# A router's one-hot products in three bfloat16 pieces, and an attention that reads its queries in place

## The chip, the cores and the metric

The kernel runs on one core of one Trainium2 chip. The metric is the device time of one execution in microseconds (us); the change is judged by the ratio of the two kernels' times.

## The reference

A transformer of two blocks on 512 tokens of width 1024, everything in float32. Two of its parts matter here. The first is the router of the mixture of experts at the end of the first block:

```python
def peer_layer(h, w_q, sub_keys, u_tab, v_tab):
    ...
    q = (hf @ w_q).reshape(T, PEER_HEADS, 2, PEER_DQ // 2)
    s = jnp.einsum('thpd,hpnd->thpn', q, sub_keys)
    sc, idx = lax.top_k(s, PEER_TOPK)                     # 8 heads, 2 x 16 of 128 keys
    cand = (sc[:, :, 0, :, None] + sc[:, :, 1, None, :]).reshape(...)
    cidx = (idx[:, :, 0, :, None] * PEER_NKEYS + idx[:, :, 1, None, :]).reshape(...)
    top_sc, pos = lax.top_k(cand, PEER_TOPK)
    eidx = jnp.take_along_axis(cidx, pos, axis=-1)        # 16 of 128 x 128 experts a head
    gate = jax.nn.softmax(top_sc, axis=-1)
    # y[t] = sum over the 8 x 16 chosen experts e of gate * gelu(u[e] . h[t]) * v[e]
```

The second is the differential attention of the second block's second layer, 8 head pairs of 2 x 64 channels with a bias that depends on the distance of key and query:

```python
    logits = jnp.einsum('bqhjd,bkhjd->bhjqk', q_blk, k) + bias[None]   # j = 0, 1: the two heads of a pair
    p = jax.nn.softmax(logits, axis=-1)
    a = p[:, :, 0] - lam_full * p[:, :, 1]
    return jnp.einsum('bhqk,bkhe->bqhe', a, v)
```

## The kernel before

All matrix products with weights run as **panels**: 128 columns of a weight matrix by its 1024 rows. SyncE (SP) loads them by DMA, 512 KB each, into a ring of four. For each panel ScalarE (ACT) copies the panel to `high_w` (L800, or L1077 during the mixture), which rounds it; GpSimd (POOL) forms the rest, `ring - high_w`, into `ring_r` (function `low`, L2012); and TensorE (PE) runs 8 x 3 matmuls of 128x512 (L379, L380, L381: high times high, high times low, low times high). PE waits for `lo_ready`, that is for POOL's rest, before a panel.

**The router.** The mixture of experts is evaluated densely: the gates of a token are laid out as a 128 x 128 table. This is done for four tiles `tt` of 128 tokens. A tile is 28 panels long on PE (they belong to the expert matrices, which are evaluated at the same time). Beside the first 12 panels VectorE (DVE) finds the top 16 keys, the 16 best pairs and the gates, which end in `slot` (token x 3 x 128: row index, column index, gate of each of 8 x 16 choices). PE transposes `slot` into a bank of PSUM (`slotP`, L595). Beside the other 16 panels the table of each token is made as a product over the 128 choices: a 128 x 128 matrix that has a one at the row index, `brng`, is the stationary operand, and one that has the gate at the column index, `arng`, the moving one (L605). Eight tokens go with a panel, in two **halves** of four (`par` 0 and 1), each with its own buffers in `st` and its own PSUM bank (6 or 7). For a half DVE waits until PE has used the buffers two halves ago (`gmm_done`), compares an iota with the indices (L1780, L1781) and multiplies the first comparison by the gates (L1782), all 128x512, and raises `hot_ready`. PE waits for `hot_ready` and for the bank (`g_evac`), ACT copies the bank to `gbuf` (L1101). POOL's one task here is `low`, one a panel.

**The second attention** comes 2,000 us later, after the projections to queries, keys and values (`qT`, `kT`, and by transposes `vtok`, all in the tensor `arena`). Beforehand POOL copies the queries and keys of a head pair (`stage_qk`, to `qs` and `ks` in `sq`) and its values (`stage_v`, to `vs`), two head pairs ahead. For each of the 8 head pairs there is a **round** (`round_b`) on PE, DVE and ACT: PE makes the 8 logits of the next pair (head `hh` 0 or 1, query tile `qt` 0 to 3, each 64 rows deep and 128x512, L679), the four products with the values of the last pair (`weighted`, L702), the transposes of this pair's probabilities (`turn`, L692, four of 128x128 for each `qt`) and the sums for the norm of the last pair (`bstat`, L720 and L722). The heads of a pair lie in rows 0 to 63 and 64 to 127 of `qT` and `kT`. DVE adds the bias (L1866) from `strip`, which ACT loads by DMA from `strips_dram`; ACT exponentiates (L1221), DVE combines the two heads, ACT copies the transposes out of PSUM (L1227). Each engine's order is written out in its own `round_b`.

Of the kernel before, what the change touches and what calls it, by code (L numbers as in the profile page):

```python
# [27 lines left out]
P = 128  # L28
# [91 lines left out]
def build(nc, panels, xT, cols, consts, lmask, keysT, oh, rel, blam, ada_rest, outT, gdram, adram, btab, strips_dram):  # L120
# [6 lines left out]
    with ctx:  # L127
# [90 lines left out]
        arng = st[:, 0:2, :].rearrange("p a (b c) -> p (a b) c", c=P)  # L218
        brng = st[:, 2:4, :].rearrange("p a (b c) -> p (a b) c", c=P)
# [4 lines left out]
        oneh = cand  # L224
        tops = sb("tops", [P, PEER_HEADS, TOPK])
# [14 lines left out]
        strip = view(20480, 2, STRIP)  # L240
        pt = view(22272, 2, TT, T)
        qs = sq[:, 3:5, :]
        ks = sq[:, 5:7, :]
# [54 lines left out]
        strip_in = [[sem(f"strip_in{s}{i}") for i in range(2)] for s in range(2)]  # L298
# [51 lines left out]
        def _(pe):  # L350
# [237 lines left out]
            for tt in range(TT):  # L588
# [58 lines left out]
            def attention(s, r, q_qkv, q_wo):  # L647
# [23 lines left out]
                def logit(n, par, hh, qt):  # L671

                    if qt == 0:
                        pe.wait_ge(a["staged"], n * 2 + 2 if s else n * 10 + (5 * hh + 5))
# [3 lines left out]
                    if s:  # L678
                        ins = t_.matmul(ps[:, qt, :], qs[own, par, qt * P:(qt + 1) * P], ks[own, par, :], start=True, stop=True)  # L679
                    else:  # L680
                        to = staged_0 if isinstance(n, int) and n == 0 else staged_in[par]
                        q2, k2, kl = to[hh], to[2 + hh], to[4]
                        t_.matmul(ps[:, qt, :], q2[:, qt * P:(qt + 1) * P], k2, start=True, stop=False)
                        ins = t_.matmul(ps[:, qt, :], q2[own, qt * P:(qt + 1) * P], kl[own, :], start=False, stop=True)  # L684
                    ins.then_inc(a["lg_done"], 1)
# [10 lines left out]
                def weighted(n, par, hh, u, kt):  # L696

                    if kt == 0:
                        pe.wait_ge(a["pt_ready"], u * 4 + 6)
                        pe.wait_ge(a["o_ready"], u * 1 + 1)  # L700
                        pe.wait_ge(a["v_staged"], n * 1 + 1)
                    ins = t_.matmul(ps[:, 6 + (hh if s == 0 else 0), :], vs[:, par, kt, :], pt[:, hh if s == 0 else par, kt, :],  # L702
# [23 lines left out]
                def round_b(n):  # L726

                    for e in range(2 * TT):
# [1492 lines left out]
```

## Time and profile before

| what | value |
|---|---|
| median of three runs | 3732.85 us (3732.74 to 3732.99) |
| the profiled execution | 3733.33 us, its span 3731.5 us |
| PE busy | 3605.7 us, 97% of the span |
| DVE busy | 2368.7 us, 63% |
| POOL busy | 1478.9 us, 40% |
| ACT busy | 1316.2 us, 35% |
| PE in the chain that ended last | 86% |
| of that the router's products (L605) | 3% |
| of that the second attention's products (L679, L702, L692) | 1% each |

The execution is read by stage, since the share of busy time is a mean: the panels alone make three quarters of the chain that ended last (L379, L380 and L381, 25% each). The median is 0.48 us under the profiled execution, and the span 1.83 us under it.

### The profile page before, as it was taken

Reading aid. Unit: us, or ns where it says so; the run is one execution under the profiler, and the core shown is the slowest. Engines: PE = TensorE matmul, PEld = TensorE weight load, DVE = VectorE, ACT = ScalarE, POOL = GpSimd, SP = SyncE. Lnnn points to the kernel's source line nnn. Section 1 sums busy time; section 2 is a strip of 40 time slices with the busy share of each in tenths; the row PEclk is TensorE's granted clock in tenths of the full one; section 3 lists DMA queues with packets and bytes.
Section 4 is the critical chain, followed back from the end, with each engine's and each line's share of the span. In section 5 each row is a group of like instructions: output and inputs, shape, how many; then the busy total and the mean of one; then the engine's idle time right before and its main releaser. Section 6 shows DMA issues by size and latency. Waiting matters only on the chain.

```text
span 3731.5 us, 48414 instructions
## 1 busy us (share of the span) xinstructions
PE 3605.7 (97%) x16366; PEld 2886.3 (77%) x16366; DVE 2368.7 (63%) x3686; ACT 1316.2 (35%) x1805; POOL 1478.9 (40%) x684
## 2 busy tenths in 40 slices
PE   6999999899999999999999999999999999999998
PEld 4777887788888888878888888765688887358886
DVE  5787897335667676268888887347674431658552
ACT  4554323334444444321211113246422232663221
POOL 2222443334343333344444444464244444124443
PEclk8999999999999999999999999999999999999999
DMA  5425322224555555676555553221122222112222
GB/s 207 153 96 191 119 92 83 91 88 129 161 167 166 168 177 158 210 235 200 200 191 192 190 188 113 91 80 50 62 96 96 98 95 99 62 49 94 99 96 85
DMA packets 267074, 486.58 MB, mean 130 GB/s; under 512 B 16769, under 2 KB 148225, under 8 KB 266657
## 3 DMA queue, kind: packets, MB, share of 16 engines
q1 hardware_dynamic: 90816, 304.12, 24.7%
q10 hardware_dynamic: 176132, 180.76, 14.9%
q8 instruction: 81, 1.33, 0.1%
q14 instruction: 45, 0.37, 0.0%
HBM read 415.48 MB, written 84.02 MB: 134 GB/s over the span
## 4 chain that ended last, share of the span: by engine, by line
PE 86%; DVE 5%; issue 4%; ACT 3%; DMA 1%; DVEq 0%; POOL 0%; SPq 0%; ACTq 0%; POOLq 0%
PE ps L379 25%; PE ps L381 25%; PE ps L380 25%; PE ps L605 3%; PE ps L702 1%; DVE ps L1664 1%; DMA ring<-panels 1%; PE ps L478 1%; PE ps L692 1%; PE ps L679 1%; PE ps L684 1%; ACT arena L1221 1%; PE ps L584 0%; DVE arena L1502 0%; PE ps L489 0%
## 5 line engine op out<-in xcount | busy, mean ns | idle before, releaser
L2012 POOL TENSOR_TENSOR ring_r<-ring,high_w 128x1024 fp32r<-128x1024 f32 x552 | 1364.4, 2473 | 2026.4 <-ACT high_w L800 1563.4
L379 PE MATMUL ps<-uT_r,high_w 128*128 128x512 f32 x2608 | 1034.8, 397 | 6.6 <-DVE part_x L1383 2.0
L381 PE MATMUL ps<-uT_r,ring_r 128*128 128x512 f32 x2608 | 1018.3, 390 | 0.0
L800 ACT ACTIVATE high_w<-ring 128x1024 fp32r<-128x1024 f32 x440 | 464.6, 1059 | 1214.4 <-PE ps L381 1050.3
L380 PE MATMUL ps<-sq_r,high_w 128*128 128x512 f32 x2032 | 791.2, 389 | 0.0
L380 PE MATMUL ps<-part,high_w 128*128 128x512 f32 x1840 | 718.5, 391 | 0.0
L379 PE MATMUL ps<-part,high_w 128*128 128x512 f32 x1664 | 652.2, 392 | 12.1 <-issue 5.1
L381 PE MATMUL ps<-part,ring_r 128*128 128x512 f32 x1664 | 649.5, 390 | 0.0
L379 PEld LDWEIGHTS ps<-uT_r,high_w 128*128 128x128 f32 x2608 | 491.6, 189 | 114.4 <-issue 9.7
L381 PEld LDWEIGHTS ps<-uT_r,ring_r 128*128 128x128 f32 x2608 | 491.0, 188 | 102.9
L380 PEld LDWEIGHTS ps<-sq_r,high_w 128*128 128x128 f32 x2032 | 381.8, 188 | 77.1 <-issue 1.0
L1372 DVE SCALAR_TENSOR_TENSOR part<-arena 128x512 fp32r<-128x512 f32 x192 | 430.6, 2243 | 6.6
L380 PEld LDWEIGHTS ps<-part,high_w 128*128 128x128 f32 x1840 | 347.1, 189 | 73.0 <-issue 1.5
L379 PEld LDWEIGHTS ps<-part,high_w 128*128 128x128 f32 x1664 | 313.5, 188 | 83.1 <-issue 10.8
L381 PEld LDWEIGHTS ps<-part,ring_r 128*128 128x128 f32 x1664 | 313.7, 189 | 65.5
L1718 DVE TENSOR_TENSOR hT<-ps,hT 128x512 f32<-128x512 f32 x80 | 55.3, 691 | 258.3 <-PE ps L381 258.2
L1780 DVE TENSOR_TENSOR st<-cst,ps 128x512 f32<-128x512 f32 x128 | 87.6, 685 | 206.2 <-PE ps L605 181.8
L1074 ACT ACTIVATE act_out<-ps 128x512 f32<-128x512 f32 x112 | 67.0, 598 | 402.6 <-PE ps L381 347.2
L380 PE MATMUL ps<-part_x,high_w 128*128 128x512 f32 x512 | 202.0, 394 | 0.0
L1373 DVE TENSOR_TENSOR part<-arena,part 128x512 fp32r<-128x512 f32 x192 | 187.1, 974 | 6.5
L1796 DVE TENSOR_TENSOR arena<-arena 128x512 f32<-128x512 f32 x192 | 139.3, 725 | 71.2 <-DMA arena<-gdram 68.6
L1715 DVE SCALAR_TENSOR_TENSOR hT<-ps,ada,hT 128x512 f32<-128x512 f32 x136 | 102.1, 751 | 125.5 <-PE ps L381 124.9
(328 smaller groups left out, 3801.2 us busy)
## 6 DMA issues: line engine op xcount, KB each, us to landing
ring<-panels SPq DMA_DIRECT2D x568, 512.0 KB, 3.4
gdram<-arena ACTq DMA_DIRECT2D x16, 2048.0 KB, 10.7
arena<-adram ACTq DMA_DIRECT2D x128, 256.0 KB, 2.7
adram<-act_out ACTq DMA_DIRECT2D x112, 256.0 KB, 3.8
arena<-gdram ACTq DMA_DIRECT2D x112, 256.0 KB, 4.8
arena<-ada_rest ACTq DMA_DIRECT2D x32, 512.0 KB, 4.5
strips_dram<-btab ACTq DMA_DIRECT2D x4, 3584.0 KB
arena<-strips_dram ACTq DMA_DIRECT2D x32, 448.0 KB, 3.3
```

Of the source, the lines that this page charges most:

```text
L379: t_.matmul(out, wh, xh, start=(k == 0), stop=False)
L380: t_.matmul(out, wh, xl, start=False, stop=False)
L381: last = t_.matmul(out, wl, xh, start=False, stop=(k == KT - 1))
L605: last = t_.matmul(ps[:, 6 + par, k * P:(k + 1) * P], brng[:, 4 * par + k, :], arng[:, 4 * par + k, :], start=True, stop=True)
L800: s_.activation(high_w[:, j % RING], ring[:, j % RING], ACT.Copy).then_inc(hi_ready, 1)
L1074: s_.activation(act_out[:, 0, :], ps[:, j, :], ACT.Gelu).then_inc(bank_free[j], 1)
L1372: S.done(v_.scalar_tensor_tensor(out=high, in0=src, scalar=1.0, in1=src, op0=ALU.mult, op1=ALU.max))
L1373: return v_.tensor_tensor(low, src, high, ALU.subtract)
L1715: ins = v_.scalar_tensor_tensor(out=hT[:, j, :], in0=ps[:, j % BANKS, :], scalar=ada[:, gain + j:gain + j + 1], in1=hT[:, j, :], op0=ALU.m ...
L1780: S.mark(v_.tensor_tensor(arng[:, four, :], keys, of_slots(0), ALU.is_equal))
L1796: S.done(v_.tensor_tensor(gel[:, j % 4, :], gel[:, j % 4, :], other, ALU.mult))
L2012: g_.tensor_tensor(ring_r[:, j], ring[:, j], high_w[:, j], ALU.subtract).then_inc(lo_ready, 1)
```

## The change

**Router.** The indices and the gates of a tile are copied from `slotP` to SBUF as bfloat16: an iota `keys_b`, the two indices `slot_b`, and the gate as three pieces `gate_b` whose sum is the float32 gate (cast, subtract, cast, subtract). The comparisons write bfloat16 one-hots (`is_a`, `is_b`), a third operation of 128x1536 multiplies `is_a` by the three pieces (`gated_a`), and PE runs for each token three bfloat16 products that add up in PSUM.

**Second attention.** `qT`, `kT` and `vtok` are read in place; POOL copies nothing. PE issues the logits in pairs, both heads of one `qt` one behind the other (`two_logits`), into banks 2`qt`+`hh` modulo 4, the weighted products two at a time, and the transposes of `qt` 0, then 1 and 2, then 3. DVE and ACT take the logits in the new order. The bias strips have two buffers (`strip_b`) and are loaded earlier, during the projections for the first pairs.

```diff
-        arng = st[:, 0:2, :].rearrange("p a (b c) -> p (a b) c", c=P)
-        brng = st[:, 2:4, :].rearrange("p a (b c) -> p (a b) c", c=P)
+        st_b = st[:].rearrange("p a b -> p (a b)").bitcast(BF16)
+        gated_a = st_b[:, 0:24 * P].rearrange("p (a g c) -> p a g c", g=3, c=P)
+        is_b = st_b[:, 24 * P:32 * P].rearrange("p (a c) -> p a c", c=P)
...
+        cand_b = cand.bitcast(BF16)
+        is_a = cand_b[:, 0:8 * P].rearrange("p (a c) -> p a c", c=P)
+        keys_b = cand_b[:, 8 * P:9 * P]
+        slot_b = cand_b[:, 9 * P:11 * P].rearrange("p (a c) -> p a c", c=P)
+        gate_b = cand_b[:, 11 * P:14 * P].rearrange("p (a c) -> p a c", c=P)
+        gate_left = cand[:, 8 * P:9 * P]
...
                             for k in range(4):
-                                last = t_.matmul(ps[:, 6 + par, k * P:(k + 1) * P], brng[:, 4 * par + k, :],
-                                                 arng[:, 4 * par + k, :], start=True, stop=True)
+                                token = 4 * par + k
+                                for piece in range(3):
+                                    last = t_.matmul(ps[:, 6 + par, k * P:(k + 1) * P], is_b[:, token, :],
+                                                     gated_a[:, token, piece, :], start=(piece == 0), stop=(piece == 2))
...
+                def two_logits(n, qt):
+
+                    if n or qt >= 2:
+                        pe.wait_ge(a["nm_ready"], 8 * n + 2 * qt - 2)
+                    for hh in range(2):
+                        own = slice(64 * hh, 64 * hh + 64)
+                        t_.matmul(ps[:, (2 * qt + hh) % BANKS, :], qT[own, n, qt * P:(qt + 1) * P], kT[own, n, :],
+                                  start=True, stop=True).then_inc(a["lg_done"], 1)
...
-                    for e in range(2 * TT):
+                    for p in range(TT):
                         if n + 1 < B_HEADS:
-                            logit(n + 1, (n + 1) % 2, e // TT, e % TT)
-                        if e < TT and n:
-                            weighted(n - 1, 1 - n % 2, 0, n - 1, e)
-                        if e >= TT - 1 and e < 2 * TT - 1:
-                            turn(n % 2, 0, n, e - TT + 1)
+                            two_logits(n + 1, p)
+                        if p < 2 and n:
+                            weighted(n - 1, 1 - n % 2, 0, n - 1, 2 * p)
+                            weighted(n - 1, 1 - n % 2, 0, n - 1, 2 * p + 1)
+                        for qt in ((), (0,), (1, 2), (3,))[p]:
+                            turn(n % 2, 0, n, qt)
...
                 slotP = ps[:, 4, 0:3 * P].rearrange("p (a b) -> p a b", a=3)
+                S.mark(v_.tensor_copy(keys_b, iota))
+                S.mark(v_.tensor_copy(slot_b, slotP[:, 0:2, :]))
+                S.done(v_.tensor_copy(gate_b[:, 0, :], slotP[:, 2, :]))
+                S.done(v_.tensor_tensor(gate_left, slotP[:, 2, :], gate_b[:, 0, :], ALU.subtract))
+                S.done(v_.tensor_copy(gate_b[:, 1, :], gate_left))
+                S.done(v_.tensor_tensor(gate_b[:, 2, :], gate_left, gate_b[:, 1, :], ALU.subtract))
...
-                            return slotP[:, n, bass.ds(i * 8 + 4 * par, 4)].unsqueeze(2).broadcast_to([P, 4, P])
-
-                        keys = iota.unsqueeze(1).broadcast_to([P, 4, P])
-                        S.mark(v_.tensor_tensor(arng[:, four, :], keys, of_slots(0), ALU.is_equal))
-                        S.done(v_.tensor_tensor(brng[:, four, :], keys, of_slots(1), ALU.is_equal))
-                        v_.tensor_tensor(arng[:, four, :], arng[:, four, :], of_slots(2), ALU.mult).then_inc(hot_ready, 1)
+                            return slot_b[:, n, now].unsqueeze(2).broadcast_to([P, 4, P])
+
+                        keys = keys_b.unsqueeze(1).broadcast_to([P, 4, P])
+                        S.mark(v_.tensor_tensor(is_a[:, four, :], keys, of_slots(0), ALU.is_equal))
+                        S.done(v_.tensor_tensor(is_b[:, four, :], keys, of_slots(1), ALU.is_equal))
+                        pieces = gate_b[:, :, now].rearrange("p g t -> p t g")
+                        v_.tensor_tensor(gated_a[:, four], is_a[:, four].unsqueeze(2).broadcast_to([P, 4, 3, P]),
+                                         pieces.unsqueeze(3).broadcast_to([P, 4, 3, P]), ALU.mult).then_inc(hot_ready, 1)
...
-                for n in range(2):
-                    stage_qk(a, n)
-                    stage_v(a, n)
...
-                for u in (6, 7):
+                for u in range(B_HEADS):
                     low_b(a, u)
```

On DVE, at the start of a tile's 16 panels, this is the order before (`cst` holds the iota, `ps` is PSUM; the ISA rows are the sequencer's and compute addresses):

```order
L1768 TENSOR_TENSOR slot<-slot,gsum 128x128
L112 UNCONDITIONAL_BRANCH
L112 ISA
L1780 ISA
L1780 TENSOR_TENSOR st<-cst,ps 128x512
L1781 ISA
L1781 TENSOR_TENSOR st<-cst,ps 128x512
L94 ISA
L1782 ISA
L1782 TENSOR_TENSOR st<-st,ps 128x512
```

And this is the changed kernel's at the same place:

```order
L1793 CAST arena<-cst 128x128
L1794 CAST arena<-ps 128x256
L1795 CAST arena<-ps 128x128
L1796 TENSOR_TENSOR arena<-ps,arena 128x128
L1797 CAST arena<-arena 128x128
L1798 TENSOR_TENSOR arena<-arena 128x128
...
L1810 TENSOR_TENSOR arena<-arena 128x512
L1811 ISA
L1811 TENSOR_TENSOR st<-arena 128x512
L94 ISA
L1813 ISA
L1813 TENSOR_TENSOR st<-arena 128x1536
```

Six operations a tile are new, the three operations of a half no longer read PSUM, and the third is three times as long.

On PE a half of the router's products is this row before:

```order
L605 MATMUL ps<-st 128x128 x4
```

and this one in the changed kernel, twelve instructions for four tokens:

```order
L613 MATMUL ps<-st 128x128 x12
```

PE's order in a round of the second attention before begins with the alternation of a logit and a weighted product, of which the last pair is shown here, and goes on so:

```order
L679 MATMUL ps<-sq 128x512
L702 MATMUL ps<-arena 128x512
L692 MATMUL ps<-cst,arena 128x128 x4
L679 MATMUL ps<-sq 128x512
L692 MATMUL ps<-cst,arena 128x128 x4
L679 MATMUL ps<-sq 128x512
L692 MATMUL ps<-cst,arena 128x128 x4
L679 MATMUL ps<-sq 128x512
L692 MATMUL ps<-cst,arena 128x128 x4
L679 MATMUL ps<-sq 128x512
L720 MATMUL ps<-sq,ones 128x512
L722 MATMUL ps<-cst,zeps 128x128 x4
```

A whole round in the changed kernel is this (L697 the logits, L716 the weighted products, L705 the transposes):

```order
L697 MATMUL ps<-arena 128x512 x2
L716 MATMUL ps<-arena 128x512 x2
L697 MATMUL ps<-arena 128x512 x2
L716 MATMUL ps<-arena 128x512 x2
L705 MATMUL ps<-cst,arena 128x128 x4
L697 MATMUL ps<-arena 128x512 x2
L705 MATMUL ps<-cst,arena 128x128 x8
L697 MATMUL ps<-arena 128x512 x2
L705 MATMUL ps<-cst,arena 128x128 x4
L735 MATMUL ps<-sq,ones 128x512
L737 MATMUL ps<-cst,zeps 128x128 x4
```

The same matmuls remain; PE changes between logits and other products 7 times in a round, 15 times before.

## Rows read from the trace of the kernel before

**Rows 1.** The page, busy time, share and instructions of each engine.

```profile
PE 3605.7 (97%) x16366; PEld 2886.3 (77%) x16366; DVE 2368.7 (63%) x3686; ACT 1316.2 (35%) x1805; POOL 1478.9 (40%) x684
```

**Rows 2.** Chain of waits, router tile 2: start, length, instructions; first and last of 16.

```profile
885.65 1.78 PE ps L605 x16
892.89 1.78 PE ps L605 x16
...
994.25 1.78 PE ps L605 x16
```

**Rows 3.** Windows: one router tile's panels, one attention round (length, engines' busy, clock, DMA).

```profile
core 0: us, PE busy (x) PEld busy (x) DVE busy (x) ACT busy (x) POOL busy (x), PEclk, DMA share, GB/s
885.00:1002.00 117.00, 117.00 (x646) 101.61 (x645) 66.95 (x141) 56.57 (x65) 38.59 (x16) 1.00 0.39 117
3246.57:3264.14 17.57, 16.82 (x51) 6.65 (x50) 11.87 (x28) 13.39 (x28) 3.32 (x5) 1.00 0.17 53
```

**Rows 4.** Timeline of one router panel: start, length, what, in brackets idle before.

```profile
885.49 1.95 PE L605 MATMUL ps<-st 128*128 128x128 f32 x16
886.71 0.69 DVE L1780 TENSOR_TENSOR st<-cst,ps 128x512 f32<-128x512 f32 x1 [2.04 <-PE ps L605]
887.31 0.68 DVE L1781 TENSOR_TENSOR st<-cst,ps 128x512 f32<-128x512 f32 x1
887.39 2.42 POOL L2012 TENSOR_TENSOR ring_r<-ring,high_w 128x1024 fp32r<-128x1024 f32 x1 [3.48 <-ACT high_w L1077]
888.13 0.69 DVE L1782 TENSOR_TENSOR st<-st,ps 128x512 f32<-128x512 f32 x1
888.74 0.68 DVE L1780 TENSOR_TENSOR st<-cst,ps 128x512 f32<-128x512 f32 x1
```

**Rows 5.** Two lines in all, DVE: ns least, median, most; first and last start.

```profile
L1566 DVE TENSOR_SCALAR arena<-arena x8: 426/1444/2466, 70.8 to 341.5; 128x512 f32<-128x512 f32 x8
...
L1742 DVE TENSOR_TENSOR arena<-arena x4: 2291/2292/2294, 826.1 to 1380.7; 128x2048 f32<-128x2048 f32 x4
```

**Rows 6.** Timeline around a DVE operation that reads two SBUF tensors, beside POOL.

```profile
1903.73 0.69 DVE L1372 SCALAR_TENSOR_TENSOR part<-arena 128x512 fp32r<-128x512 f32 x1
...
1909.00 2.39 POOL L2012 TENSOR_TENSOR ring_r<-ring,high_w 128x1024 fp32r<-128x1024 f32 x1 [1.42 <-ACT high_w L800]
1909.17 2.77 DVE L1372 SCALAR_TENSOR_TENSOR part<-arena 128x512 fp32r<-128x512 f32 x1
```

**Rows 7.** DVE's timeline between two router tiles, top of the keys to first one-hot.

```profile
992.12 0.28 DVE L1728 MAX8 arena<-arena 128x8 f32<-128x128 f32 x1
...
1056.02 0.29 DVE L1768 TENSOR_TENSOR slot<-slot,gsum 128x128 f32<-128x128 f32 x1
1062.01 0.69 DVE L1780 TENSOR_TENSOR st<-cst,ps 128x512 f32<-128x512 f32 x1 [5.70 <-PE ps L595]
```

**Rows 8.** PE's timeline at and in a round of the second attention, and its end.

```profile
3246.57 1.05 PE L722 MATMUL ps<-cst,zeps 128*128 128x128 f32 x8
3247.55 1.12 PE L679 MATMUL ps<-sq 64*128 64x512 f32 x2
3248.61 1.13 PE L702 MATMUL ps<-arena 128*128 128x512 f32 x2
3249.66 1.12 PE L679 MATMUL ps<-sq 64*128 64x512 f32 x2
...
3255.89 0.60 PE L692 MATMUL ps<-cst,arena 128*128 128x128 f32 x4
...
3259.93 0.63 PE L692 MATMUL ps<-cst,arena 128*128 128x128 f32 x4 [0.75 <-ACT arena L1227]
...
3263.19 1.13 PE L720 MATMUL ps<-sq,ones 128*128 128x512 f32 x2
...
3311.52 3.60 PE L702 MATMUL ps<-arena 128*128 128x512 f32 x8
```

**Rows 9.** PE's timeline at the second attention's start.

```profile
3179.40 3.67 PE L679 MATMUL ps<-sq 64*128 64x512 f32 x8
3183.85 1.11 PE L692 MATMUL ps<-cst,arena 128*128 128x128 f32 x4 [0.79 <-DVE arena L1901]
3184.89 2.07 PE L679 MATMUL ps<-sq 64*128 64x512 f32 x2
```

**Rows 10.** PE's first logit, timeline cut at 3172.5 us.

```profile
3172.38 0.66 PE L679 MATMUL ps<-sq 64*128 64x512 f32 x1 [3.33 <-POOL sq L2081]
```

**Rows 11.** Windows of L679 alone: length, PE busy (records), PEld busy, clock.

```profile
3174.60:3177.10 2.50, 2.50 (x7) 1.58 (x7) 0.51 0.00 0
```

**Rows 12.** Windows, the second attention's first round, columns as in Rows 3.

```profile
3185.00:3202.00 17.00, 17.00 (x32) 5.71 (x32) 9.26 (x27) 8.58 (x23) 0.00 (x0) 0.63 0.18 54
```

More of the change, by code:

```diff
@@ L297, in build @@
         hid_ready = [sem(f"hid_ready{i}") for i in range(3)]
-        strip_in = [[sem(f"strip_in{s}{i}") for i in range(2)] for s in range(2)]
+        strip_in = [[sem(f"strip_in{s}{i}") for i in range(2 + 2 * s)] for s in range(2)]
         att = []
@@ L677, in logit @@
                     own = slice(64 * hh, 64 * hh + 64)
[L678 to L685, printed above, removed]
+                    to = staged_0 if isinstance(n, int) and n == 0 else staged_in[par]
+                    q2, k2, kl = to[hh], to[2 + hh], to[4]
+                    t_.matmul(ps[:, qt, :], q2[:, qt * P:(qt + 1) * P], k2, start=True, stop=False)
+                    t_.matmul(ps[:, qt, :], q2[own, qt * P:(qt + 1) * P], kl[own, :], start=False, stop=True).then_inc(a["lg_done"], 1)
+                def two_logits(n, qt):
[5 more added lines that the diff above has]
+                                  start=True, stop=True).then_inc(a["lg_done"], 1)
                 def turn(par, src, u, qt):
@@ L758, in attention @@
                 else:
-                    for hh in range(2):
-                        for qt in range(TT):
-                            logit(0, 0, hh, qt)
+                    for qt in range(TT):
+                        two_logits(0, qt)
                     for n in range(B_HEADS):
@@ L1207, in attention @@
                         root(RS_NORM[3], 4)
+                    if j == 2:
+                        if s == 0:
+                            act.wait_ge(strips_out, 64)
+                        strips(0, 0)
+                        strips(1, 1)
                     if j > 16:
@@ L1267, in round_b @@
                         if more:
-                            exp(n + 1, (n + 1) % 2, e // TT, e % TT)
-                            if e % TT == TT - 1 and n + 2 < B_HEADS:
-                                strips(2 * n + 4 + e // TT, e // TT)
+                            exp(n + 1, (n + 1) % 2, e % 2, e // 2, e)
+                            if e >= 6 and n + 3 < B_HEADS:
+                                strips(2 * n + 6 + e % 2, e % 2)
                         if e == 1 and n >= 2:
@@ L1290, in quarters @@
                         strips(i * 4 + (c + 3), (c + 1) % 2)
-                strips(0, 0)
-                strips(1, 1)
                 for b in range(BANKS):
@@ L1318, in attention @@
                 else:
-                    exps(0, 0, 0)
-                    exps(0, 0, 1)
+                    strips(2, 0)
+                    strips(3, 1)
+                    for e in range(2 * TT):
+                        exp(0, 0, e % 2, e // 2, e)
+                    strips(4, 0)
+                    strips(5, 1)
                     for n in range(B_HEADS):
@@ L1971, in attention @@
                 else:
-                    for hh in range(2):
-                        strip_wait(0, hh)
-                        for qt in range(TT):
-                            unit(0, 0, hh, qt)
+                    for e in range(2 * TT):
+                        if e < 2:
+                            strip_wait(0, e)
+                        unit(0, 0, e % 2, e // 2, e)
                     for n in range(B_HEADS):
```

66 lines of the change are left out of this document (27 added, 39 removed).

## The prediction

> **What bounds the kernel now.** The page comes first: PE is busy for 97% of the span, the other engines for 35 to 63% [rows 1]. Such shares say little of one stage, so the two stages of the change are read apart.
>
> In the router the chain of waits shows the same product group L605 every 7.24 us (892.89 - 885.65), 1.78 us long [rows 2]; the rest, 5.46 us, is a panel's 24 matmuls, 227 ns each. PE is busy in all of the 117.00 us, its clock full; DVE works 66.95 us of them [rows 3]. In the timeline DVE idles 2.04 us before a half, until PE has read the old one-hots, and POOL, with one operation a panel, waits 3.48 us for ACT [rows 4]. So the router is bound by PE alone, and DVE has room.
>
> In the second attention a round is 17.57 us with PE busy for 16.82 and ACT for 13.39 [rows 3]; the timeline shows PE alternating, some 1.05 us from one start to the next, with a single wait of 0.75 us for ACT in the rows [rows 8]. PE bounds it, with ACT not far behind.
>
> **Router: PE's part.** Sixteen records of fp32 products took 1.78 us a panel, 111 ns each; 24 bfloat16 products come in their place. None stands in this trace. The lower bound is one pass at the rate of the panel's matmuls: 128 of 512 columns in 227 ns is 57 ns, so 24 take 1.37 us. The upper bound is the fp32 record's 111 ns: 2.66 us. PE's panel becomes 6.83 to 8.12 us. I take 60 ns (6.9 us), since the panel matmuls too load new weights each time and keep their rate.
>
> **Router: DVE's part.** Of a half, from start to start: 0.60 us for the first comparison, 0.82 for the second (with the wait for its write), 0.61 for the third [rows 4]. The comparisons keep 512 elements. The third grows to 1536: 2048 elements took 2.292 us [rows 5] and 512 took 0.69, so 1.043 ns an element, and 1024 more are 1.07 us: 1.68. A half is 3.10 us, a panel 6.20. No row has a 16-bit operand; I take the float32 rate, as each operation has an operand in which one element is repeated 128 times, which leaves little to fetch in pairs. The other end is twice the rate: a one-operand operation of 512 elements took 0.43 us [rows 5] where two operands take 0.69, that is half the element time of 0.53 less; halved in all three, the half would be 0.33 + 0.55 + 0.88 = 1.76 us.
>
> The Trainium skill bears on this in "Vector Engine (DVE) Microarchitecture Reference", section 5.1, Performance modes: with two operands of 2 bytes the engine can give two results per cycle, but with one of them reading one element 16 times it ran at one per cycle on trn2. No run here shows it yet. By that rule the half is 3.10 us; by the bare dtype it would be 1.76.
>
> **Router: DVE against POOL.** This is the step that decides. Before, every operation of the half read `slotP` or other PSUM on one side, and those were not held up: L1782 took 0.69 us inside POOL's 2.42 [rows 4]. Where DVE reads two SBUF tensors, it is different: L1372 takes 0.69 us alone, but 2.77 us when it starts 0.17 us after POOL's `low`, and ends 0.55 us after POOL's end (1909.17 + 2.77 against 1909.00 + 2.39) [rows 6]. It did not work while POOL did, and lost 2.08 us. The changed operations read `keys_b`, `slot_b`, `is_a` and `gate_b`, all in `arena`: two SBUF operands each. POOL has 16 `low` in the window, 38.59 us, 2.41 each [rows 3], one a panel. Since DVE will hardly pause, every one meets a DVE operation. I take 2.08 us a panel; the ends are 0 (no hold for 16-bit) and 2.41. DVE's panel is then 6.20 + 2.08 = 8.28 us against PE's 6.9: DVE becomes the bound.
>
> What follows: PE waits about 1.4 us a panel for `hot_ready`. Behind it on PE stands only the next panel, and ACT's copies and POOL wait for that. POOL's wait for DVE is covered by its 3.48 us of idle time.
>
> Per tile, from DVE's first operation: before, 1062.01 to the end of the tile's last L605. Sixteen panels are 16 x 7.24 = 115.8 us, of which the first's 24 matmuls run from 1061.4, so about 115.4. After: six preparatory operations, 0.29 us for 128 elements [rows 7], with waits for writes 2.1 us; 32 x 3.10 = 99.2; 16 x 2.08 = 33.3; a last half's products and the panel's end 1.2. Sum 135.8 us, 20.4 more; four tiles **+81.6 us**. Without the hold: PE's 16 x 6.9, less than before by 5.4 a tile.
>
> The top-16 search behind it stays hidden: from 992.12 to 1056.31 is 64.2 us, and DVE then idled 5.70 us for the slots' transposes [rows 7]. DVE now starts it some 3 us nearer to PE's end, which leaves about 2. If that cover went, each us would cost 4.
>
> **Second attention.** PE's round: switching is what made one logit cost 1.05 us [rows 8]; in a run of eight records a logit is 0.92 (3.67 / 4, [rows 9]), four weighted products are 3.60, a turn about 0.55, `bstat` about 1.95 [rows 8]. Whether the two heads of a pair run at once, in rows 0 to 63 and 64 to 127 of the array, is shown in a short stretch at half clock: 7 logit records in 2.50 us, 0.36 each [rows 11], where a logit of two records elsewhere at that clock takes 2.07 us, about 1.0 each [rows 9]. So a pair costs about one logit, 0.96, four 3.84; the round 3.84 + 3.60 + 2.2 + 1.95 = 11.6 us. If pairs don't overlap, it is 15.3.
>
> The other engines keep their work: ACT 13.39 us, DVE 11.87 [rows 3]. ACT is the next bound, and it waits in each round where a head's logits are not ready. Between 13.39 (no wait) and 17.57 (nothing gained) I take 15.0. Six full rounds at 2.57 less are 15.4 us. PE's 3.33 us before the first logit, waiting for POOL's copy [rows 10], go, since the copies are gone; what is late next is the strips, loaded long before. And the first logits ran at half clock after that wait [rows 11]: 2 us. Sum **-20.7 us**. The ends: -30 with ACT at 13.39 throughout (6 x 4.18 and the 5.3), and +10 if the clock is at half for two rounds and nothing is gained elsewhere: 11.6 us of PE becomes 23.2, 5.6 over 17.57. The first round shows that this can be: PE had waited 0.79 us, and the granted clock was 0.63 [rows 9, 12].
>
> The copies of strips, 32 as before, only start earlier, beside panels whose DMA share in the router was 0.39 [rows 3]; I count nothing. If that cover went, a panel's load would be late once.
>
> **Sum.** 3733.3 + 81.6 - 20.7 = 3794.2 in the profiled execution; the median stands 0.5 us lower: **3794 us**, slower by 1.6%.
>
> **Rivals.**
> *PE stays the bound in the router*, because 16-bit operations run at twice the rate (DVE 3.52 + 2.08 = 5.60 a panel) or because POOL doesn't hold them (6.20). Both are under PE's 6.83. The router then gains 64 x (7.24 - 6.83) = 26 us at 57 ns a product, and the whole is 3733 - 26 - 21 = 3686 us; at 111 ns it loses 56, and it is 3768. It decides at 24 x r + 5.46 = 7.24 + (20.7 - 7.5) / 64: under about 82 ns the kernel is faster by more than 0.2%. Against the hold not applying: the rows show it for two SBUF operands at any start. For the rate: an operand repeated element by element. I give both together 0.12, of which 0.09 are faster by over 0.2%.
> In that case the Trainium skill's "TensorE: Matmul & The Clock Gate", Back-to-back issue gap, which has 81 ns for a 128-column product that loads its weights, would make 24 x 81 = 1.94 us and take away the gain in the router; the panel's rows here go the other way.
> *The hold is there, and PE's clock falls too.* PE, which now waits 1.4 us a panel, drops to the lower of its two levels, 1.2 of 2.4 GHz, as at the attention's start after waits of 3.33 and 0.79 us [rows 9, 10, 12]. A panel at half clock takes at least 2 x 6.83 = 13.7 us, 5.4 over 8.28; in a quarter of 64 panels that is 86 us: 3880. Against it: the round's wait of 0.75 us left the clock at 1.00 [rows 3, 8]. 0.07.
> My case, DVE the bound through the hold: 0.81.
>
> **Range and chances.** The measurement of this kernel tells 0.2%, 7.5 us, from no change. My case alone runs from 3785 (attention -30) to 3825 (attention +10); a hold of 2.41 us adds 21 to the forecast, and one of 1.5 takes off 37, to 3748 with the attention at its best. The range **3750 to 3830** leaves out the rival with PE bound at most of its prices (0.10) and the clock's (0.07). Faster 0.10, same 0.02, slower 0.88.
>
> **What would show it.** In the changed kernel: the group of three bfloat16 operations on DVE with L1813 near 1.76 us free and some 3.8 when it meets `low`; the router's period at 8.3 us, with PE's idle time before L613 ended by L1813; DVE busy nearly throughout these four stretches; POOL's `low` ending about 2.3 us after a DVE operation. In the attention rounds of 15 us, no wait for POOL, ACT close to full. Wrong would be: L1813 near 0.96 us, DVE operations that run inside POOL's without delay, or a granted clock well under 1.00 in the router.

## The result, and the profile after

| | time | ratio to before |
|---|---|---|
| before, median of 4 | 3732.80 us | |
| forecast | 3794 us (3750 to 3830) | 1.016 |
| changed, median of 4 | 3814.74 us (3811.86 to 3819.49) | 1.0221 (1.0203 to 1.0239) |

The change makes the kernel slower, in the direction and nearly by the amount forecast; 81.9 us instead of 61. The first profiled execution of the changed kernel was disturbed (PE at a granted clock of 0.574 from end to end, 5801 us) and is left out of the ratio; the rows below are from a second one, the first experiment's.

The page's first part of the changed kernel, to be read against [rows 1]:

```profile
PE 3567.6 (94%) x16878; PEld 2850.1 (75%) x16878; DVE 2657.1 (70%) x3710; ACT 1319.9 (35%) x1805; POOL 1471.4 (39%) x660
```

PE works 38 us less than before and the kernel takes 82 longer: PE waits for something new. DVE works 288 us more. The timeline of DVE, POOL and PE in the router's steady panels shows for what:

```profile
944.80 2.49 POOL L2046 TENSOR_TENSOR ring_r<-ring,high_w 128x1024 fp32r<-128x1024 f32 x1 [5.92 <-ACT high_w L1092]
944.95 2.88 DVE L1810 TENSOR_TENSOR arena<-arena 128x512 bf16<-128x512 bf16 x1
945.09 0.84 PE L613 MATMUL ps<-st 128*128 128x128 bf16 x12 [1.34 <-DVE st L1813]
947.76 0.68 DVE L1811 TENSOR_TENSOR st<-arena 128x512 bf16<-128x512 bf16 x1
948.59 1.76 DVE L1813 TENSOR_TENSOR st<-arena 128x1536 bf16<-128x1536 bf16 x1
950.26 0.69 DVE L1810 TENSOR_TENSOR arena<-arena 128x512 bf16<-128x512 bf16 x1
...
953.20 2.51 POOL L2046 TENSOR_TENSOR ring_r<-ring,high_w 128x1024 fp32r<-128x1024 f32 x1 [5.91 <-ACT high_w L1092]
953.37 2.88 DVE L1810 TENSOR_TENSOR arena<-arena 128x512 bf16<-128x512 bf16 x1
```

DVE hardly pauses. A half that nobody disturbs takes 950.26 to 953.37, 3.11 us, where 3.10 was forecast; L1813 takes 1.76 us. Once a panel L1810 starts just behind POOL's operation and takes 2.88 us instead of 0.68: 2.20 us of hold (the time that DVE's operation loses to POOL's), where 2.08 was taken. The period is 953.20 - 944.80 = 8.40 us (8.28 forecast, 7.24 before). In the windows of four such panels DVE is busy 32.50 of 33.64 us and PE 28.23, at full clock:

```profile
936.69:970.33 33.64, 28.23 (x192) 22.95 (x193) 32.50 (x25) 14.38 (x17) 9.99 (x5) 1.00 0.32 94
```

Between two tiles the timeline shows what was not forecast. [Rows 7] had DVE idle for 5.70 us here, with the search long done:

```profile
1077.75 2.39 POOL L2046 TENSOR_TENSOR ring_r<-ring,high_w 128x1024 fp32r<-128x1024 f32 x1
1077.82 4.47 DVE L1779 TENSOR_TENSOR arena<-piu,cst 128x2048 f32<-128x2048 f32 x1
...
1087.29 0.31 ACT L1108 ACTIVATE slot<-slot 128x128 f32<-128x128 f32 x1 [7.46 <-DVE slot L1786]
...
1088.54 0.55 PE L601 MATMUL ps<-cst,slot 128*128 128x128 f32 x3 [1.57 <-DVE slot L1790]
...
1090.54 2.52 POOL L2046 TENSOR_TENSOR ring_r<-ring,high_w 128x1024 fp32r<-128x1024 f32 x1 [10.40 <-ACT high_w L1092]
1091.14 2.47 DVE L1810 TENSOR_TENSOR arena<-arena 128x512 bf16<-128x512 bf16 x1 [0.34 <-DVE arena L1798]
...
1093.24 2.59 POOL L2046 TENSOR_TENSOR ring_r<-ring,high_w 128x1024 fp32r<-128x1024 f32 x1 [0.18 <-ACT high_w L1092]
1093.53 2.85 DVE L1811 TENSOR_TENSOR st<-arena 128x512 bf16<-128x512 bf16 x1
...
1096.34 2.34 POOL L2046 TENSOR_TENSOR ring_r<-ring,high_w 128x1024 fp32r<-128x1024 f32 x1 [0.51 <-ACT high_w L1092]
1096.52 3.77 DVE L1813 TENSOR_TENSOR st<-arena 128x1536 bf16<-128x1536 bf16 x1
...
1100.35 1.46 PE L613 MATMUL ps<-st 128*128 128x128 bf16 x12 [5.75 <-DVE st L1813]
```

The search also has operations that read SBUF twice. In this tile's search one of them was held before (4.37 us instead of 2.29); now two are, L1779 with 4.47 us among them, and the cast of the key indices takes 1.78 us instead of 0.29. PE waits 1.57 us for the slots. ACT, which does its work in a written order, stands 7.46 us before the slots' exponential (L1108; 0.95 us in the kernel before), with panels to copy behind it; POOL, idle for 10.40 us, then has three operations to do in a row, and each of them holds one of the first half's three. PE waits 5.75 us for the first product, and behind this wait PE's granted clock is at its lower level, 1.2 of 2.4 GHz:

```profile
1099.70:1106.40 6.70, 4.41 (x28) 3.86 (x29) 6.41 (x7) 2.11 (x2) 0.00 (x0) 0.50 0.01 2
```

The twelve products take 1.46 us there instead of 0.84, the panel behind them 6.4 us instead of 5.46, and a little later DVE in its turn waits 2.48 us for PE (3.74 and 2.83 in the next two tiles). The other three tiles show the like, with 7 to 10 us at the lower level.

In the second attention PE's timeline, round by round, answers to [rows 8]:

```profile
3307.62 1.05 PE L737 MATMUL ps<-cst,zeps 128*128 128x128 f32 x8
3308.60 1.13 PE L697 MATMUL ps<-arena 64*128 64x512 f32 x4
3309.66 1.98 PE L716 MATMUL ps<-arena 128*128 128x512 f32 x4
...
3319.22 0.63 PE L705 MATMUL ps<-cst,arena 128*128 128x128 f32 x4 [2.52 <-ACT arena L1247]
...
3322.19 1.05 PE L737 MATMUL ps<-cst,zeps 128*128 128x128 f32 x8
```

A round is 3322.19 - 3307.62 = 14.57 us (17.57 before). Two logits, four records, take 1.06 us from start to start, as much as one did before. PE now waits 2.52 us for ACT, in this round and in each of the others; that ACT would bound it was forecast. The other rounds took 15.84, 14.94, 15.88 and 14.89 us, 15.2 in the mean with this one. Two windows, each from a round's first logit to the next round's, show that the longer one has a lower granted clock:

```profile
3308.60:3323.18 14.58, 12.06 (x52) 5.64 (x51) 11.61 (x28) 12.88 (x27) 0.80 (x1) 1.00 0.20 61
3323.18:3339.37 16.19, 13.67 (x51) 6.70 (x50) 11.61 (x28) 14.25 (x30) 1.73 (x2) 0.89 0.25 84
```

### The profile page after: what moved, and what is told of

Same layout as the page of the kernel before. It is cut to its first block, busy times and chain, and to the rows that moved or that the text cites. A ratio compares the mean times of both kernels' runs of the same rounds, so it can differ in the third digit from the quotient of the medians.

```text
span 5799.7 us, 49419 instructions
## 1 busy us (share of the span) xinstructions
PE 5712.9 (99%) x16878; PEld 3386.4 (58%) x16878; DVE 2642.7 (46%) x3710; ACT 1316.3 (23%) x1805; POOL 1442.7 (25%) x660
## 4 chain that ended last, share of the span: by engine, by line
PE 97%; DVE 2%; issue 1%; ACT 1%; DMA 0%; POOL 0%; DVEq 0%; ACTq 0%; POOLq 0%
PE ps L387 28%; PE ps L385 28%; PE ps L386 28%; PE ps L716 3%; PE ps L613 2%; PE ps L484 2%; PE ps L705 1%; PE ps L697 1%; PE ps L495 1%; PE ps L689 0%; PE ps L590 0%; PE ps L414 0%; PE ps L688 0%; PE ps L448 0%; PE ps L501 0%
## 5 line engine op out<-in xcount | busy, mean ns | idle before, releaser
L385 PE MATMUL ps<-uT_r,high_w 128*128 128x512 f32 x2608 | 1490.7, 572 | 3.0 <-DVE part_x L1405 2.0
L387 PE MATMUL ps<-uT_r,ring_r 128*128 128x512 f32 x2608 | 1469.9, 564 | 0.0
L386 PE MATMUL ps<-sq_r,high_w 128*128 128x512 f32 x2032 | 1133.4, 558 | 0.0
L386 PE MATMUL ps<-part,high_w 128*128 128x512 f32 x1840 | 1030.0, 560 | 0.0
L385 PE MATMUL ps<-part,high_w 128*128 128x512 f32 x1664 | 929.4, 559 | 4.3 <-DVE part L2002 2.6
L387 PE MATMUL ps<-part,ring_r 128*128 128x512 f32 x1664 | 926.3, 557 | 0.0
L386 PEld LDWEIGHTS ps<-part,high_w 128*128 128x128 f32 x1840 | 398.4, 217 | 285.0 <-issue 156.1
L385 PEld LDWEIGHTS ps<-part,high_w 128*128 128x128 f32 x1664 | 357.4, 215 | 262.1 <-issue 140.2
L1394 DVE SCALAR_TENSOR_TENSOR part<-arena 128x512 fp32r<-128x512 f32 x192 | 505.5, 2633 | 6.6
L386 PE MATMUL ps<-part_x,high_w 128*128 128x512 f32 x512 | 295.5, 577 | 0.0
L1089 ACT ACTIVATE act_out<-ps 128x512 f32<-128x512 f32 x112 | 66.9, 597 | 872.7 <-PE ps L387 872.7
L1813 DVE TENSOR_TENSOR st<-arena 128x1536 bf16<-128x1536 bf16 x128 | 225.0, 1758 | 18.3 <-DVE st L1811 0.2
L1811 DVE TENSOR_TENSOR st<-arena 128x512 bf16<-128x512 bf16 x128 | 218.9, 1710 | 0.0
```

Of the source, the lines that this page charges most:

```text
L385: t_.matmul(out, wh, xh, start=(k == 0), stop=False)
L386: t_.matmul(out, wh, xl, start=False, stop=False)
L387: last = t_.matmul(out, wl, xh, start=False, stop=(k == KT - 1))
L1394: S.done(v_.scalar_tensor_tensor(out=high, in0=src, scalar=1.0, in1=src, op0=ALU.mult, op1=ALU.max))
L1811: S.done(v_.tensor_tensor(is_b[:, four, :], keys, of_slots(1), ALU.is_equal))
L1813: v_.tensor_tensor(gated_a[:, four], is_a[:, four].unsqueeze(2).broadcast_to([P, 4, 3, P]), pieces.unsqueeze(3).broadcast_to([P, 4, 3, P]) ...
```

## The experiments

Each was timed in three or more rounds beside the kernel before.

| experiment | time, us | ratio (interval) |
|---|---|---|
| 1 changed, again | 3814.47 | 1.0215 (1.0198 to 1.0232) |
| 2 attention alone | 3708.92 | 0.9931 (0.9914 to 0.9948) |
| 3 router alone | 3845.48 | 1.0295 (1.0277 to 1.0312) |
| 4 one-hots' operands in PSUM | 3708.87 | 0.9931 (0.9914 to 0.9947) |
| 5 two pieces | 3743.91 | 1.0032 (1.0019 to 1.0044) |
| 6 hold alone | 3737.49 | 1.0012 (1.0002 to 1.0021) |
| 7 in place, unpaired | 3734.79 | 1.0000 (0.9990 to 1.0009) |
| 8 operands in PSUM, search repaired | 3684.32 | 0.9873 (0.9857 to 0.9890) |
| 9 changed, search repaired | 3798.76 | 1.0181 (1.0164 to 1.0198) |
| 10 pairs in the same rows | 3712.48 | 0.9949 (0.9932 to 0.9966) |

**1. The changed kernel again.** No edit.

> The changed kernel once more, for a profile at full clock. Theory A (DVE, held up once a panel by GpSimd, bounds the router): the group of the router's products comes every 8.3 us, PE waits there 1.4 us a panel, DVE's L1811 or L1813 last some 2.1 us longer when they meet GpSimd's operation, and the attention's rounds are 15 us. Theory B (the router costs no more than that, but the attention gives nothing): the same router, rounds of 17.5 us. Theory C (PE's products or its clock are the cost): PE is without waits in the router, at a period well over 8.3 us or a granted clock under 0.9 there. Time 3812 to 3820 us.

The rows above: theory A holds in the period, the held operations and the rounds. C falls for the steady panels, where PE's clock was 1.00; it was lower only at the tiles' starts.

**2 and 3. Each half alone.** The router's or the attention's lines of the diff are undone.

> The change of the second attention alone, with the router of before. Theory A: 3712 us (3733 - 21). Theory B: 3733 us, no gain. If the difference of 20 us between the measured 3815 and the forecast 3794 is the router's, 3712 or less; if it is the attention's, 3733.

> The change of the router alone, with the attention of before. Theory A: 3815 us if only the router's 82 us were right, 3835 if the attention gains its 21 us and the router costs 102. Theory B: 3815 us. The two parts should add up to the whole change within 3 us, as they are 1700 us apart.

The attention alone gains 23.7 us (20.7 forecast), so B falls, and the whole surplus is the router's: 112.8 us alone, 105.6 beside the new attention, 81.6 forecast. The halves add up to 89 us, not to 82; the executions of one of these kernels differ by up to 9 us among themselves (3839.78 to 3848.48 here), and in the four traces, which give 5.6 us, the router itself costs the same either way (108.4 and 108.8 us, from the first transposes of the slots to the last product). Of the rest, 4.4 us lie ahead of the router and between it and the second attention, in stages that neither half changes, and 0.9 in the attention; what set them there was not followed.

**4. One operand of each one-hot operation in PSUM.** It does the same work on DVE and PE, with float32 for the operands in PSUM and for the iota.

```diff
-                S.mark(v_.tensor_copy(slot_b, slotP[:, 0:2, :]))
...
+                pieceP = ps[:, 5, 0:3 * P].rearrange("p (a b) -> p a b", a=3)
+                S.mark(v_.tensor_copy(pieceP[:, 0, :], slotP[:, 2, :]))
...
-                            return slot_b[:, n, now].unsqueeze(2).broadcast_to([P, 4, P])
+                            return slotP[:, n, now].unsqueeze(2).broadcast_to([P, 4, P])
...
-                        pieces = gate_b[:, :, now].rearrange("p g t -> p t g")
+                        pieces = pieceP[:, :, now].rearrange("p g t -> p t g")
```

> The changed kernel, but each of the three operations of a half reads one operand from PSUM: the indices from the transposed slots as before, the gate's parts from a free PSUM bank, so that GpSimd should hold none of them up. PE's 24 bfloat16 products a panel and DVE's 6.2 us a panel stay. Theory A: DVE is done in 6.2 us, PE bounds the router again at 6.8 to 7.0 us a panel, and the whole is 3680 to 3710 us, under the time of before. Theory C (the products or the clock cost it): no better than the changed kernel, 3790 us or more. In between, at 6.2 us plus some wait of DVE's, 3720 to 3760 us.

Its timeline shows L1812 and L1814 inside POOL's operation at their free lengths, and DVE waiting for PE again, 0.62 us a panel:

```profile
915.39 0.69 DVE L1811 TENSOR_TENSOR arena<-cst,ps 128x512 bf16<-128x512 f32 x1 [0.62 <-PE ps L613]
916.00 0.68 DVE L1812 TENSOR_TENSOR st<-cst,ps 128x512 bf16<-128x512 f32 x1
916.28 2.42 POOL L2047 TENSOR_TENSOR ring_r<-ring,high_w 128x1024 fp32r<-128x1024 f32 x1 [4.49 <-ACT high_w L1092]
916.82 1.75 DVE L1814 TENSOR_TENSOR st<-arena,ps 128x1536 bf16<-128x1536 bf16 x1
```

The chain of waits is PE's, with this group every 6.90 us (907.65 - 900.75):

```profile
900.75 1.36 PE ps L613 x24
907.65 1.36 PE ps L613 x24
```

So a bfloat16 product costs 1.36 / 24 = 57 ns, the lower bound of the forecast's range. All 105.6 us go, at one stroke: 3708.87 is the time of experiment 2. That the operands are float32 now is not the reason, since experiment 6 shows float32 operations held as well. POOL's three operations in a row behind 10.40 us of idle time are still there at a tile's start, and hold nothing. But the 22 us that 64 panels of 6.90 instead of 7.24 should give don't show. In the trace some 20 of them are lost at the tiles: PE waits some 1.57 us for the search before three of the four, and in such a tile 2.14 us for the second half, since DVE has no head start; in the first tile it waits 2.01 and 2.25 us; and in two tiles the clock is at its lower level for 3 us.

**5. A shorter third operation.** The products and pieces are two for each token.

```diff
-                                for piece in range(3):
+                                for piece in range(2):
...
-                        pieces = gate_b[:, :, now].rearrange("p g t -> p t g")
+                        pieces = gate_b[:, 0:2, now].rearrange("p g t -> p t g")
```

> The changed kernel with two of the gate's three pieces (the last piece, the smallest, is left out of the gates): DVE's third operation is 128x1024 instead of 128x1536, PE makes 16 products a panel. Theory A (DVE's work plus one hold a panel set the period): a half is 3.10 - 0.53 = 2.57 us, a panel 2 x 2.57 + 2.20 = 7.34 us, still over PE's 5.46 + 16 x 0.057 = 6.37; 64 x 1.07 = 68 us less than the changed kernel, 3746 us. If the time were lost at the tiles' starts and in the search alone, and not in the steady panels, it would stay at 3805 us or more; if the length of the third operation did not matter because GpSimd sets the pace, too.

3743.91 us, 71 less (68 expected): the length of DVE's operation is paid. The timeline of one panel:

```profile
1120.95 2.66 POOL L2046 TENSOR_TENSOR ring_r<-ring,high_w 128x1024 fp32r<-128x1024 f32 x1 [4.47 <-ACT high_w L1092]
1121.47 3.21 DVE L1813 TENSOR_TENSOR st<-arena 128x1024 bf16<-128x1024 bf16 x1
...
1126.03 1.22 DVE L1813 TENSOR_TENSOR st<-arena 128x1024 bf16<-128x1024 bf16 x1
...
1128.06 2.67 POOL L2046 TENSOR_TENSOR ring_r<-ring,high_w 128x1024 fp32r<-128x1024 f32 x1 [4.46 <-ACT high_w L1092]
```

The period is 7.11 us (1128.06 - 1120.95), 1.29 less than in the changed kernel, where the two shorter operations make 1.08; the hold, 1.99 us (3.21 - 1.22), is shorter as well. 64 such panels would be 83 us; part of that is lost again at the tiles' starts, where DVE waits 4.21 us for PE in the second tile (2.48 in the changed kernel). The 71 us are near the expected 68 with two errors that partly cancel.

**6. The hold without the longer operation.** The old float32 router, with the slots in SBUF.

```diff
+                S.done(v_.tensor_copy(slotT[:], ps[:, 4, 0:3 * P].rearrange("p (a b) -> p a b", a=3)))
...
-                            return slotP[:, n, bass.ds(i * 8 + 4 * par, 4)].unsqueeze(2).broadcast_to([P, 4, P])
+                            return slotT[:, n, bass.ds(i * 8 + 4 * par, 4)].unsqueeze(2).broadcast_to([P, 4, P])
```

> The attention of the change with the router of before, but the transposed slots are copied to SBUF once a tile, so that all three float32 operations of a half read SBUF alone and GpSimd can hold them. Theory A: each panel loses 2.2 us on DVE, 2 x 2.03 + 2.20 = 6.26 us, which is under PE's 7.24, so that the time stays at the 3709 us of the attention alone, plus 1 to 3 us a tile for the copy and the start: 3710 to 3722 us. Rival (the hold costs its 2.2 us a panel whatever DVE's room): 3709 + 141 = 3850 us.

A miss: 3737.49, 29 us over the attention alone, neither the 1 to 13 of A nor the rival's 141. The chain shows A right in the steady panels, 7.24 us with PE as the bound:

```profile
910.26 1.78 PE ps L610 x16
917.50 1.78 PE ps L610 x16
```

The 29 us lie at the starts of the tiles. Three of them are 8.2 us longer than before, PE needs 1.35 us more up to the transposes of each, and the first loses 1.3. It is the same burst as in the changed kernel:

```profile
1067.41 2.43 POOL L2033 TENSOR_TENSOR ring_r<-ring,high_w 128x1024 fp32r<-128x1024 f32 x1 [8.07 <-ACT high_w L1089]
1067.49 2.89 DVE L1800 TENSOR_TENSOR st<-cst,slotT 128x512 f32<-128x512 f32 x1
...
1070.31 2.36 POOL L2033 TENSOR_TENSOR ring_r<-ring,high_w 128x1024 fp32r<-128x1024 f32 x1 [0.47 <-ACT high_w L1089]
1070.53 2.69 DVE L1801 TENSOR_TENSOR st<-st,slotT 128x512 f32<-128x512 f32 x1
...
1073.28 1.16 PE L610 MATMUL ps<-st 128*128 128x128 f32 x8 [1.83 <-DVE st L1801]
...
1077.47 2.08 PE L610 MATMUL ps<-st 128*128 128x128 f32 x8 [3.03 <-DVE st L1801]
```

PE waits 1.83 and 3.03 us, and the x8 record then takes 2.08 us instead of 1.16: the granted clock is 0.50 from 1076.4 us on, for 6.8 us. From the slots' transposes to the last product this tile took 124.5 us, 116.4 before; the waits are 4.9 us of the 8.2, and the clock is the likely rest.

**7. In place, but in the old order.** The kernel before without `stage_qk` and `stage_v` in the second attention; `logit` and `weighted` read `qT`, `kT` and `vtok`.

```diff
-                        ins = t_.matmul(ps[:, qt, :], qs[own, par, qt * P:(qt + 1) * P], ks[own, par, :], start=True, stop=True)
+                        ins = t_.matmul(ps[:, qt, :], qT[own, n, qt * P:(qt + 1) * P], kT[own, n, :], start=True, stop=True)
```

> The kernel before, whose second attention reads queries, keys and values in place and has no copies, but keeps the old order of logits, transposes and strips. Theory A (PE's changes of operation and the pairs bring the shorter rounds, the missing copies only the start): rounds stay at 17.5 us, 3 to 6 us less, 3727 to 3730 us. Rival (reading in place is what brings the gain): rounds of 15 us, 3709 us.

The rounds stay at 17.5 us, as A has it, but the 3 to 6 us don't show (the interval leaves room for 3.7 at most). Its timeline at the start shows why:

```profile
3172.83 0.82 ACTq L1216 DMA_DIRECT2D arena<-strips_dram  x2
3173.48 14.03 PE L679 MATMUL ps<-arena 64*128 64x512 f32 x24 [0.69 <-ACT arena L1199]
3177.70 0.69 DVE L1867 CUSTOM_DVE_ANT_0 arena<-ps,arena 128x512 f32<-128x512 f32 x1 [5.62 <-PE ps L679]
```

PE no longer waits for the copy (0.69 us, not 3.33), but DVE's first bias comes 4.87 us after the strip was asked for, and the first turn 15.1 us after the first logit instead of 11.5 [rows 9, 10]. From PE's last work before the attention, DVE's first bias comes after 4.9 us, and in the kernel before after 4.6: the copy had been hidden behind the strip. In the changed kernel, which loads the strips far earlier, DVE's first bias starts 1.3 us after the first logit.

**8. A better kernel.** Experiment 4, with the search's indices and iota in PSUM and the transposes of the slots in the middle of the twelfth panel.

```diff
-                S.done(v_.tensor_copy(ix16[:], ix16u[:]))
+                S.mark(v_.tensor_copy(ps[:, 5, 0:TOPK], iota[:, 0:TOPK]))
+                S.mark(v_.tensor_copy(hixP[0], hixu[:, :, 0, :]))
+                S.done(v_.tensor_copy(hixP[1], hixu[:, :, 1, :]))
...
+                panel(2 * Q_PEER + PER_TILE * tt + 2, 3, (uT_r, sq_r), unit=4, ks=range(0, 4))
                 pe.wait_ge(slot_ready, 3 * (tt + 1))
...
+                panel(2 * Q_PEER + PER_TILE * tt + 2, 3, (uT_r, sq_r), unit=4, ks=range(4, 8))
```

> The changed kernel with the operands in PSUM as in the fourth experiment, and two repairs to what that lost: the indices and the iota that the search compares are copied to PSUM too, so that GpSimd does not hold its 2048-element operations, and PE transposes the slots in the middle of the twelfth panel, 2.7 us earlier, so that DVE has a head start. Theory A: PE bounds all of the router at 6.89 us a panel, without idle time before the transposes (1.57 us before) and little at the first halves (2.1 before); 64 x 0.35 = 22 us less than the attention alone: 3687 us, 3684 to 3696. If the search is as long as before, or DVE is late at the first halves all the same: 3700 to 3709 us.

3684.32 us, 1.3% under the kernel before and 24.6 under experiment 2 (22 expected): now the 57 ns products pay. PE stands in its chain of waits with 6.89 us a panel, and the transposes start without a wait in all four tiles.

**9. The same repair on the changed kernel**, with its one-hots from SBUF.

> The changed kernel with its one-hots built from SBUF, as it is, and the two repairs of the eighth experiment: the search's indices and iota in PSUM, the slots' transposes in the middle of the twelfth panel. Theory A (the 20 us over the forecast are the search that is no longer hidden and the burst of GpSimd operations that it causes at a tile's start): the steady period stays at 8.4 us, PE's idle time before the transposes (1.57 us) and most of its 5.75 and 1.64 us before the first halves go, 5 to 7 us a tile, 3787 to 3795 us. Rival (the surplus is in the steady panels or in the clock): no more than 5 us less than the changed kernel, 3809 us or more.

3798.76 us, 15.7 less than the changed kernel (14.2 when each is set against its own runs of the kernel before) and 4 over the upper end expected. The search's wait is gone; the burst is not, although ACT now stands only 2.87 us before the exponential (17 of DVE's operations are held in three of the four tiles, as in the changed kernel, and PE waits 5.60 us once at the second tile's start). ACT's wait for the search is then not its only cause. The trace has two table loads of 1.28 us each on ACT there and a wait of 1.54 us for a DMA, ahead of its next copy; what each of them is worth was not tried.

**10. Both heads of a pair in the same rows**, in experiment 2.

```diff
-                        own = slice(64 * hh, 64 * hh + 64)
+                        own = slice(0, 64)
```

> The attention of the change with the router of before, but both logits of a pair read rows 0 to 63 (so the second head's logits are the first's), in the same order: the two can't use the array at the same time. Theory A (a pair runs at the price of one logit because its heads lie in different rows): a pair takes 1.9 to 2.1 us instead of 1.13, PE's round 3.4 to 4 us more; as PE waits 2.5 us for ScalarE in a round now, rounds of 15.5 to 17 us and 3712 to 3721 us. Rival (fewer changes of operation alone bring the gain): rounds of 15.2 us as with the pairs, 3709 us.

PE's timeline at the start of a round:

```profile
3203.35 1.98 PE L694 MATMUL ps<-arena 64*128 64x512 f32 x4
3205.26 1.98 PE L713 MATMUL ps<-arena 128*128 128x512 f32 x4
```

The window of this round:

```profile
3202.36:3217.94 15.58, 15.46 (x51) 7.10 (x50) 11.44 (x27) 11.44 (x24) 0.00 (x0) 1.00 0.15 55
```

And the windows of two rounds of experiment 2, whose pairs lie in different rows:

```profile
3199.80:3215.98 16.18, 13.66 (x51) 6.41 (x50) 11.82 (x30) 14.01 (x30) 1.27 (x1) 0.89 0.17 58
3231.95:3246.76 14.81, 12.29 (x51) 5.88 (x50) 11.40 (x27) 11.86 (x24) 0.06 (x1) 0.98 0.16 57
```

A pair takes 1.91 us from start to start, where it took 1.06 in different rows: the two heads did run at once. But the round is 15.58 us in all five rounds (15.3 was worked out for PE's part), because PE now works through what it waited for: its wait for ACT is 0.12 us a round instead of 2.52, and the granted clock is 1.00 throughout. Experiment 2, from which this kernel differs in the rows alone, has rounds of 16.18, 15.97, 14.82, 16.03 and 14.75 us, 15.55 in the mean, the three long ones at 0.89 to 0.91 of the clock. So running at once shortens a round where the clock is full (14.57 us in the changed kernel), but in the mean of experiment 2's rounds nothing of it is left, as three of them are longer at the lower clock. In the changed kernel two are, and the mean is 15.2. Of the 2.0 us that a round gains in experiment 2, running at once brings next to nothing. The 3.6 us between the two kernels' times are within the noise of the intervals; in the traces they lie ahead of these rounds and behind them.

## Why the prediction was right, point by point

**The step that decides** held: DVE's operations on two SBUF tensors lose 2.2 us to each of POOL's (2.08 taken), and with them DVE becomes the router's bound. Experiment 4 takes away the hold and with it the whole loss; 5 shows the operation's length paid; 6 shows that the hold alone, where DVE has room, costs nothing in a steady panel. One reading went too far, that the rows show the hold "at any start". [Rows 6] show one start. The trace of the kernel before has 200 of these operations (L1372): the 145 that began while POOL's ran took 2.76 to 2.93 us, and the 28 that began up to 0.68 us ahead of POOL's took 0.69, and it was POOL's operation that took longer, up to 2.95 us instead of 2.40:

```profile
1898.11 0.69 DVE L1372 SCALAR_TENSOR_TENSOR part<-arena 128x512 fp32r<-128x512 f32 x1
1898.13 2.92 POOL L2012 TENSOR_TENSOR ring_r<-ring,high_w 128x1024 fp32r<-128x1024 f32 x1 [3.08 <-ACT high_w L800]
```

For the sum this changed nothing, since DVE, with hardly a pause, has its next operation held.

**The rate of 16-bit operations** is the float32 rate: 1.76 us for 1536 elements and 0.68 for 512, 1.05 ns for each element more. The Trainium skill's "Vector Engine (DVE) Microarchitecture Reference", section 5.1, has one result per cycle for two 2-byte operands of which one repeats an element; the trace agrees.

**PE's products** cost 57 ns (60 taken). The Trainium skill's "TensorE: Matmul & The Clock Gate", Back-to-back issue gap, has 81 ns for such a stream; the trace differs, and the measurement decides. 57 ns lies under the 82 ns below which the rival had the kernel faster, and without the hold it is.

**The router's sum** was mis-sized: 105.6 us instead of 81.6. Two terms of it were off. A tile from DVE's first operation was to take 135.8 us and took 141.4 (the second tile, 1089.12 to 1230.52): 17 holds of 2.14 us instead of 16 of 2.08 are 3.1 us, and DVE's wait for PE after the burst at the tile's start is 2.5. The four tiles took 140.4, 141.4, 142.6 and 141.7 us. And "the top-16 search stays hidden, which leaves about 2" was wrong: the search took 67.9 us (1020.62 to 1088.48) instead of 64.2, 2.2 for one more held operation and 1.5 for the held cast, and from one tile's last product to the next transposes PE needed 66.9 us instead of 65.1. The 1.8 us of three tiles and the 5.7 of four, in the mean, are 28 us; in the traces the router's end is 26.8 us later than forecast, and in the times the surplus is 24. Experiment 9 shows some 15 us of it to hang on the search and the late start; the burst's part was not taken away by itself.

**The attention's term** came out near, 23.7 us (20.7), with rounds of 15.2 us (15.0) and ACT as the next bound, but partly by luck. In the traces of experiment 2 and of the kernel before, 3.3 us come up to the first logit, 9.5 from there to the first sums for the norm, and 12.2 in the next five rounds, 2.3 of which stand for one round of the kernel before that was longer at the lower clock (19.8 us). The forecast had 3.3 for the start, 2 for the clock there and 15.4 for six rounds. Its two reasons were weighed wrongly: the price of a pair is that of one logit, but this shortened the rounds of experiment 2 by nothing in the mean, and experiment 7 shows no gain from leaving out the copies without the earlier strips.

**The rivals.** PE as the bound is what experiment 4 has, at the forecast's 6.9 us; its 3686 us were reached only with the search repaired (3684). The clock did not fall in steady panels that wait 1.3 us each, so the rival's 86 us did not come. It did fall at every tile's start of the changed kernel, for 7 to 10 us, after waits of up to 5.75 us; in experiment 6 after waits of 1.8 and 3 us; and in two of the changed kernel's five attention rounds, though PE waits 2.52 us in all five.

## What to carry to other kernels

Before moving an operand from PSUM to SBUF, look which engine's operations will run beside it: a two-SBUF operation of DVE that begins while POOL's runs waits out the whole of it, and where DVE has no room the price is once per POOL operation, not per DVE operation. When one engine gets slower, look at what it does between the stages as well: work that was hidden by 2 to 6 us (the search, the copies) decides whether a gain in the steady stage arrives. Read the price of an edit with its neighbours still in place: the copies were hidden by the strips, and what the pairs saved PE became a wait for ACT, behind which the clock fell.

## What was not expected of the hardware

Beside the holds themselves, it was their order that mattered: an engine that was kept waiting (POOL, 10.40 us idle behind ACT) does its backlog in a row, and three operations in 8 us held each of DVE's first three. And a conversion that reads one SBUF tensor was held, too: the cast of the 256 key indices took 0.30 us in a tile of the kernel before, and 2.01 in experiment 4, where it started 0.53 us after POOL's operation:

```profile
1202.20 2.39 POOL L2047 TENSOR_TENSOR ring_r<-ring,high_w 128x1024 fp32r<-128x1024 f32 x1 [3.05 <-ACT high_w L1092]
1202.73 2.01 DVE L1762 CAST arena<-arena 128x256 f32<-128x256 uint32 x1
```
